# Banded attention with the two key blocks packed into one tile: a step of a two-block transformer forward pass

## The chip, the cores and the metric

The kernel runs on 1 core of one Trainium2 chip. The metric is the device time of one execution in microseconds (us).

## What is computed

The program is one forward pass over 512 tokens of width 1024 in float32: a SwiGLU, a gated linear attention, a cross-attention, another SwiGLU, then a differential attention with a pooling mixer, a convolutional GLU, a sliding-window attention, and a second convolutional GLU. The change lies in the sliding-window attention alone. Per block of 128 queries the reference does:

```python
C_Q_HEADS, C_KV_HEADS, C_HEAD_DIM, C_WINDOW, QBLK = 16, 2, 64, 128, 128
a_idx = jnp.arange(QBLK)[:, None]
j_idx = jnp.arange(2 * QBLK)[None, :]        # the previous and the own key block
rel = QBLK + a_idx - j_idx
alibi = -slopes[:, :, None, None] * rel.astype(jnp.float32)
def block(args):
    qi, i = args
    ...
    key_pos = (i - 1) * QBLK + j_idx
    valid = (rel >= 0) & (rel < C_WINDOW) & (key_pos >= 0)
    bias = jnp.where(valid, alibi, MASK_VALUE)
    s = jnp.einsum('bqhgd,bkhd->bhgqk', qi.astype(jnp.float32), kb) * scale + bias
    m = jnp.maximum(jnp.max(s, axis=-1, keepdims=True), sink)
    p = jnp.exp(s - m)
    denom = jnp.sum(p, axis=-1, keepdims=True) + jnp.exp(sink - m)
    return jnp.einsum('bhgqk,bkhd->bqhgd', p / denom, vb)
```

A window of 128 over two blocks of 128 keys leaves two triangles: query a sees the keys j > a of the previous block and the keys j <= a of its own. Each key column is thus valid in exactly one of the two blocks for a given query.

## The kernel before

All weights stream through the chip in units of 1024 columns (8 tiles of 128x128). A float32 matrix product is made of three products of float32r parts: each unit is split into an upper half (`w_hi`, ScalarE, L180) and a lower half (`w_lo`, GpSimd, L191), and `products` (L238 to L240) multiplies upper by upper, upper by lower and lower by upper. GpSimd lowers the units in the order of the stream. SyncE loads unit u into one of 4 slots when unit u - 4 has been lowered; the upper half of unit u is made when unit u - 4 has been multiplied.

The class `WindowAttention` (L2164) is one stage. Its units are k, q0, q1, v, q2 to q7 and 8 output units. It runs 16 steps, n = 0 to 15: 4 groups of 4 heads times 4 query blocks (i = n mod 4). A step with i = 0 has one key block, the 12 others have two. Per step the work passes through these functions:

- `scores(n)` (TensorE, L2287): 4 products, one for each head, 128 or 256 key columns, into banks 2 and 3 or 4 and 5.
- `maxima(n)` (VectorE): a 4-element COPY of the sinks (L2476, for i < 2 alone), 4 instructions that scale a head's scores and add the bias (L2480), and one maximum over the 4 heads (L2485).
- `exps(n)` (ScalarE, L2392): 4 exponentials with their sums.
- `share(n)` (VectorE, L2493): the reciprocals of the sums.
- `divide(n)` (GpSimd, L2551): 4 multiplications of p by the shares, one for each head.
- `turn_p(n)` (TensorE, L2301): a 128x128 transpose for each head and key block, 8 in a step with two blocks, into banks 6 and 7, both of them for each n.
- `copy_turned(n)` (ScalarE, L2402): one copy for each bank into `p_turned`.
- `values(n)` (TensorE, L2314): the products with v, then, in six of the steps (`FILLED`), some products of the output projection (2 or 4 tiles).
- `upper(n)` (ScalarE, L2409) and `lower(n)` (VectorE, L2503, and L2502 in the `FILLED` steps): the two parts of the result, which free its bank.

Every engine runs its instructions in program order, and the orders are written out by hand. TensorE's is, per step n: scores(n + 2), a projection of q4, q5, q6 or q7 if n is 1, 3, 5 or 7, values(n - 3), turn_p(n - 1), and query statistics (L2271, two columns each) at n = 1, 5, 9. VectorE's is maxima(n + 1), share(n), lower(n - 4), the reading of a new projection (L2459). ScalarE's is copy_turned(n - 2), upper(n - 4), exps(n + 1), squares, upper halves of weights. GpSimd's is divide(n) and at n = 1, 3, 5, 7 one lower half (L191); after step 15 it lowers what is left, first the output unit 3. The tail of TensorE is:

```python
for n in range(self.STEPS):
    ...
    if n >= self.STEPS - 2:
        self.out.tensor_part(n - (self.STEPS - 2), self.EARLY[n - (self.STEPS - 2)])
values(last - 2); turn_p(last); values(last - 1)
self.out.tensor_part(2, self.EARLY[2])
self.out.tensor_part(3, self.EARLY[3])
values(last)
```

`tensor_part(3, ...)` is 18 long products with output unit 3 and waits for its lower half. `own(engine, instruction, sem, value)` lets the engine wait for its own instruction. `Turns` hands two banks of PSUM round.

## Time and profile before

| what | value |
|---|---|
| median of 3 runs | 2185.52 us (2184.82 to 2185.82) |
| profiled execution | 2183.24 us |
| its span, first to last instruction | 2181.4 us |
| mean granted TensorE clock | 0.998 |
| busy: TensorE, GpSimd, VectorE, ScalarE | 2161.9, 945.5, 943.0, 853.5 us |
| first score product to last product with v (L2287, L2314) | 1692.2 to 1789.8 us |

In the profile PE is TensorE (PEld its weight loads), DVE is VectorE, ACT is ScalarE, POOL is GpSimd and SP is SyncE. Times in the rows are in us from the span's start, where not marked otherwise; L12 is line 12 of the kernel. A PE matmul's record overlaps the next one's, so the chain's pieces show its pace better than the durations do. "[0.42 <-ACT x]" is idle time of the engine before an instruction and who ended it.

### The profile page before, as it was taken

To read this page: it belongs to the slowest core of one execution; us is meant where nothing else is said; L and a number is where in the kernel's file an instruction comes from. 1 tells how busy PE (TensorE), PEld (TensorE's weight loads), DVE (VectorE), ACT (ScalarE), POOL (GpSimd) and SP (SyncE) were. 2 spreads that over 40 slices of the span, in tenths; PEclk is the share of its full clock that TensorE was granted. 3 is DMA by queue.
4 is the path that set the end of the run, shared out by engine and by line. 5 is a ranking of instruction groups with operands and counts; after the bars stand their busy time and mean duration, and the time that the engine had idled before them with its cause. 6 is when DMAs were issued, how large, how long until landed. Compare 5 with 4: busy or idle time off the path is not lost.

```text
span 2181.4 us, 29042 instructions
## 1 busy us (share of the span) xinstructions
PE 2161.9 (99%) x10378; PEld 1783.7 (82%) x10378; DVE 943.0 (43%) x1304; ACT 853.5 (39%) x1265; POOL 945.5 (43%) x457
## 2 busy tenths in 40 slices
PE   8999999999999999999999999999999999999999
PEld 7888887788888888888887778888888778888887
DVE  6222222555556622222326956555322666555400
ACT  5222222423444432223334644444323665444421
POOL 3444444433382444444442344444544435444443
PEclk9999999999999999999999999999999999999999
DMA  5333333222352233233342123333333103333332
GB/s 189 98 96 96 96 106 113 78 78 68 106 159 74 71 112 96 96 96 99 106 136 58 40 87 97 96 96 96 108 108 132 50 29 107 97 96 98 97 112 78
DMA packets 58974, 210.26 MB, mean 96 GB/s; under 512 B 6800, under 2 KB 7568, under 8 KB 58512
## 3 DMA queue, kind: packets, MB, share of 16 engines
q1 hardware_dynamic: 57024, 202.33, 29.9%
q10 hardware_dynamic: 1872, 6.83, 0.8%
q8 instruction: 55, 0.90, 0.2%
q14 instruction: 23, 0.19, 0.0%
HBM read 207.05 MB, written 2.10 MB: 96 GB/s over the span
## 4 chain that ended last, share of the span: by engine, by line
PE 95%; DVE 3%; ACT 1%; issue 0%; DMA 0%; SPq 0%; DVEq 0%; ACTq 0%
PE psum L238 29%; PE psum L240 29%; PE psum L239 29%; PE psum L262 1%; PE psum L264 1%; PE psum L263 1%; PE psum L1779 0%; PE psum L2287 0%; PE psum L2301 0%; ACT swa_p L2392 0%; PE psum L2314 0%; PE psum L869 0%; PE psum L876 0%; DVE xattn_mem_lo L1574 0%; DMA w_raw<-in_stream 0%
## 5 line engine op out<-in xcount | busy, mean ns | idle before, releaser
L191 POOL TENSOR_TENSOR w_lo<-w_raw,w_hi 128x1024 fp32r<-128x1024 f32 x375 | 905.4, 2422 | 1133.4 <-ACT w_hi L180 1133.1
L238 PE MATMUL psum<-x_hi,w_hi 128*128 128x512 f32 x1816 | 712.7, 392 | 8.3 <-DVE x_lo L301 6.8
L240 PE MATMUL psum<-x_hi,w_lo 128*128 128x512 f32 x1816 | 707.9, 390 | 0.0
L239 PE MATMUL psum<-x_lo,w_hi 128*128 128x512 f32 x1816 | 707.7, 390 | 0.0
L180 ACT ACTIVATE w_hi<-w_raw 128x1024 fp32r<-128x1024 f32 x378 | 393.2, 1053 | 520.5 <-PE psum L240 490.3
L238 PEld LDWEIGHTS psum<-x_hi,w_hi 128*128 128x128 f32 x1816 | 340.9, 188 | 85.8 <-issue 11.8
L240 PEld LDWEIGHTS psum<-x_hi,w_lo 128*128 128x128 f32 x1816 | 340.8, 188 | 72.5
L239 PEld LDWEIGHTS psum<-x_lo,w_hi 128*128 128x128 f32 x1816 | 341.1, 188 | 71.2 <-issue 0.2
L285 DVE SCALAR_TENSOR_TENSOR x<-psum,x 128x512 f32<-128x512 f32 x64 | 44.3, 691 | 365.9 <-PE psum L240 365.3
L238 PE MATMUL psum<-ffn_hidden_hi,w_hi 128*128 128x512 f32 x352 | 136.9, 389 | 0.0
L239 PE MATMUL psum<-ffn_hidden_lo,w_hi 128*128 128x512 f32 x352 | 136.9, 389 | 0.0
L238 PE MATMUL psum<-glu_hidden_hi,w_hi 128*128 128x512 f32 x352 | 136.9, 389 | 0.0
L239 PE MATMUL psum<-glu_hidden_lo,w_hi 128*128 128x512 f32 x352 | 136.9, 389 | 0.0
L240 PE MATMUL psum<-ffn_hidden_hi,w_lo 128*128 128x512 f32 x352 | 136.9, 389 | 0.0
L240 PE MATMUL psum<-glu_hidden_hi,w_lo 128*128 128x512 f32 x352 | 136.9, 389 | 0.0
L592 ACT ACTIVATE ffn_hidden_hi<-row_d 128x512 f32 (+1 forms) x44 | 27.8, 632 | 225.2 <-DVE row_d L651 225.2
L640 DVE TENSOR_TENSOR row_d<-psum,rstd 128x512 f32<-128x512 f32 x44 | 30.4, 692 | 192.5 <-PE psum L240 192.4
L301 DVE SCALAR_TENSOR_TENSOR x_lo<-x,columns,x_hi 128x512 fp32r<-128x512 f32 x56 | 89.9, 1612 | 47.2 <-ACT x_hi L334 47.2
L640 DVE TENSOR_TENSOR row_b<-psum,rstd 128x512 f32<-128x512 f32 x44 | 30.4, 691 | 129.1 <-PE psum L240 129.1
L586 ACT ACTIVATE row_d<-row_b,columns 128x512 f32<-128x512 f32 x44 | 36.0, 819 | 126.6 <-DVE row_b L640 126.6
L238 PEld LDWEIGHTS psum<-ffn_hidden_hi,w_hi 128*128 128x128 f32 x352 | 66.1, 188 | 13.8
L239 PEld LDWEIGHTS psum<-glu_hidden_lo,w_hi 128*128 128x128 f32 x352 | 66.1, 188 | 13.8
(352 smaller groups left out, 2594.7 us busy)
## 6 DMA issues: line engine op xcount, KB each, us to landing
w_raw<-in_stream SPq DMA_DIRECT2D x378, 512.0 KB, 3.6
swa_bias<-in_swa_bias ACTq DMA_DIRECT2D x1, 2048.0 KB, 8.3
out<-x SPq DMA_DIRECT2D x8, 256.0 KB, 4.5
ab_bias<-in_ab_bias ACTq DMA_DIRECT2D x1, 1792.0 KB, 7.3
x<-in_x_in SPq DMA_DIRECT2D x5, 256.0 KB, 7.4
xattn_mem<-in_mem ACTq DMA_DIRECT2D x1, 1024.0 KB, 5.1
x<-in_x_in ACTq DMA_DIRECT2D x3, 256.0 KB, 5.4
w_raw<-in_stream SPq DMA_DIRECT2D x2, 256.0 KB, 3.8
```

Source lines behind the costliest of these rows:

```text
L180: act.activation(self.w_hi[:, place % SPLIT_SLOTS, :], self.w_raw[:, place % RAW_SLOTS, :], ACT.Copy).then_inc(self.w_hi_ready, 1)
L191: pool.tensor_tensor(self.w_lo[:, split, :], self.w_raw[:, raw, :], self.w_hi[:, split, :].bitcast(F32), ALU.subtract).then_inc(self.w_lo_ ...
L238: pe.matmul(out, w_hi, hi[:, k0 + j, :], start=first and j == order[0], stop=False)
L239: pe.matmul(out, w_hi, lo[:, k0 + j, :], start=False, stop=False)
L240: mm = pe.matmul(out, w_lo, hi[:, k0 + j, :], start=False, stop=last and j == order[-1])
L262: pe.matmul(out, hi[:, k, rows], w_hi, start=start, stop=False, skip_group_check=True)
L263: pe.matmul(out, hi[:, k, rows], w_lo, start=False, stop=False, skip_group_check=True)
L285: own(dve, dve.scalar_tensor_tensor(c.x[:, m, :], y, factor, c.x[:, m, :], ALU.mult, ALU.add), c.x_updated, self.done(m))
L301: dve.scalar_tensor_tensor(c.x_lo[:, m, :], c.x[:, m, :], self.gain_column(m), c.x_hi[:, m, :].bitcast(F32), ALU.mult, ALU.subtract).then_ ...
L586: act.activation(out[:], row[:, PAD:PAD + T], ACT.Identity, bias=self.table(f"f_conv_b{self.conv}", f, part * FT), scale=self.table(f"f_co ...
L592: act.activation(self.tile(self.h_hi, f), self.row3(c.row_d), ACT.Copy).then_inc(self.hidden_hi_ready, 1)
L640: own(dve, dve.tensor_tensor(up_row, up_bank, c.rstd[:], ALU.mult), self.up_scaled, f + (self.done + 1))
```

## The change

For a step with two key blocks, both blocks' scores are still computed. Then VectorE selects in PSUM: where the key index is above the query index it copies the previous block's score over the own block's (two `copy_predicated`, each waited for). From there one tile of 128 keys per head carries both triangles through bias, maximum, exponential, division, transpose and copy. The bias table and the arrays `s` and `p` are packed the same way. The division is one GpSimd instruction for 4 heads instead of four. A step's four transposes go to one bank, and the steps alternate between banks 6 and 7. After the copy, GpSimd takes the turned tile apart (`part`): it multiplies by a 0/1 mask for the previous block's triangle and subtracts that from the tile for the own block's. `values(n)` waits for it. GpSimd does part(n - 2) behind divide(n), and part(14) and part(15) behind the loop, all ahead of the units that are lowered after it. Of `values`, the number of products stays.

```diff
-    END = 2 * P + 1
+    END = P + 1
...
-            self.bias = sb("bias", [P, 16, 2 * P])
+            self.bias = sb("bias", [P, 17, 2 * P])
             self.s, self.p = sb("s", [P, 2, 4, self.END]), sb("p", [P, 3, 4, self.END])
-            self.p_turned = sb("p_turned", [P, 2, 4, 2, P])
+            self.p_turned = sb("p_turned", [P, 2, 2, 4, P])
...
-            self.sums, self.shares = sb("sums", [P, 2, 4]), sb("shares", [P, 2, 4])
+            self.sums, self.shares = sb("sums", [P, 2, 4]), sb("shares", [P, 2, 4, 1])
             self.qk_gain, self.eps64 = sb("qk_gain", [P, 1]), sb("eps64", [P, 1])
+            self.earlier_key, self.earlier_turned = self.bias[:, 16:17, 0:P], self.bias[:, 16:17, P:2 * P]
...
-        return ([i - 1, i], 0) if i else ([0], P)
+        return [i - 1, i] if i else [0]
+
+    @staticmethod
+    def parted(n):
+
+        return 2 * (n - n // TB)
...
         def turn_p(n):
 
-            blocks, first = self.keys(n)
-            pe.wait_ge(self.p_ready, 4 * n + 4)
-            if n >= 1:
-                pe.wait_ge(self.p_copied, 2 * n)
+            pe.wait_ge(self.p_ready, n + 1)
+            if n >= 2:
+                pe.wait_ge(self.p_copied, n - 1)
             for head in range(4):
-                for b in range(len(blocks)):
-                    at, source = (head % 2 * 2 + b) * P, first + b * P
-                    mm = pe.transpose(c.psum[:, 6 + head // 2, at:at + P], self.p[:, n % 3, head, source:source + P],
-                                      c.ident[:])
+                mm = pe.transpose(c.psum[:, 6 + n % 2, head * P:(head + 1) * P], self.p[:, n % 3, head, 0:P], c.ident[:])
             mm.then_inc(self.p_turned_done, 1)
 
         def values(n):
 
-            blocks, _ = self.keys(n)
-            pe.wait_ge(self.p_copied, 2 * n + 2)
+            blocks = self.keys(n)
+            pe.wait_ge(self.p_copied, n + 1)
+            if len(blocks) > 1:
+                pe.wait_ge(self.p_parted, self.parted(n))
             bank = turns.take(pe, f"values{n}")
             for head in range(4):
                 t, half = divmod(head, 2)
                 rows = slice(HALF * half, HALF * half + HALF)
                 for b, block in enumerate(blocks):
                     mm = pe.matmul(bank[rows, t * P:(t + 1) * P], self.v[:, block, rows],
-                                   self.p_turned[:, n % 2, head, b, :], start=b == 0, stop=b == len(blocks) - 1)
+                                   self.p_turned[:, n % 2, len(blocks) - 1 - b, head, :], start=b == 0,
+                                   stop=b == len(blocks) - 1)
...
         def exps(n):
-            _, first = self.keys(n)
             act.wait_ge(self.max_ready, n + 1)
             if n >= 3:
                 act.wait_ge(self.p_turned_done, n - 2)
             for head in range(4):
-                act.activation(self.p[:, n % 3, head, first:self.END], self.s[:, n % 2, head, first:self.END], ACT.Exp,
+                act.activation(self.p[:, n % 3, head, :], self.s[:, n % 2, head, :], ACT.Exp,
                                bias=self.negated[:, n % 2, head:head + 1],
                                accum_out=self.sums[:, n % 2, head:head + 1]).then_inc(self.exp_done, 1)
 
         def copy_turned(n):
-            blocks = len(self.keys(n)[0])
             act.wait_ge(self.p_turned_done, n + 1)
             if n >= 2:
                 act.wait_ge(self.values_done, n - 1)
-            for half in range(2):
-                act.activation(self.p_turned[:, n % 2, 2 * half:2 * half + 2, 0:blocks, :],
-                               c.bank(6 + half).rearrange("p (h b q) -> p h b q", h=2, b=2)[:, :, 0:blocks, :], ACT.Copy
-                               ).then_inc(self.p_copied, 1)
+            act.activation(self.p_turned[:, n % 2, 0, :, :].rearrange("p h q -> p (h q)"), c.bank(6 + n % 2), ACT.Copy
+                           ).then_inc(self.p_copied, 1)
...
         def maxima(n):
 
             g, i = divmod(n, TB)
-            blocks, first = self.keys(n)
-            width = len(blocks) * P
             if n >= 2:
                 dve.wait_ge(self.exp_done, 4 * (n - 1))
             if i < 2:
-                chain.own(dve, dve.tensor_copy(self.s[:, n % 2, :, 2 * P], c.column("c_sinks", 4 * g, 4)))
+                chain.own(dve, dve.tensor_copy(self.s[:, n % 2, :, P], c.column("c_sinks", 4 * g, 4)))
             dve.wait_ge(self.scores_done, n + 1)
+            banks = [c.bank(2 + n % 2 * 2 + half).rearrange("p (t b k) -> p t b k", t=2, b=2) for half in range(2)]
+            if i:
+                for bank in banks:
+                    chain.own(dve, dve.copy_predicated(
+                        bank[:, :, 1, :], self.earlier_key.bitcast(I32).to_broadcast([P, 2, P]), bank[:, :, 0, :]))
             for head in range(4):
                 t, half = divmod(head, 2)
                 dve.scalar_tensor_tensor(
-                    self.s[:, n % 2, head, first:2 * P], c.psum[:, 2 + n % 2 * 2 + half, t * 2 * P:t * 2 * P + width],
+                    self.s[:, n % 2, head, 0:P], banks[half][:, t, min(i, 1), :],
                     self.q_rstd[:, 2 * g + t, 2 * i + half:2 * i + half + 1],
-                    self.bias[:, 4 * g + head, first:2 * P], ALU.mult, ALU.add).then_inc(self.scores_read, 1)
+                    self.bias[:, 4 * g + head, (0 if i else P):(P if i else 2 * P)], ALU.mult, ALU.add
+                    ).then_inc(self.scores_read, 1)
             dve.wait_ge(self.scores_read, 4 * n + 4)
-            own(dve, dve.tensor_reduce(self.negated[:, n % 2, :], self.s[:, n % 2, :, first:self.END], AX.X, ALU.max,
+            own(dve, dve.tensor_reduce(self.negated[:, n % 2, :], self.s[:, n % 2, :, :], AX.X, ALU.max,
                                        negate=True), self.max_ready, n + 1)
 
         def share(n):
 
             dve.wait_ge(self.exp_done, 4 * n + 4)
             if n >= 2:
-                dve.wait_ge(self.p_ready, 4 * (n - 1))
-            own(dve, dve.reciprocal(self.shares[:, n % 2, :], self.sums[:, n % 2, :]), self.shares_ready, n + 1)
+                dve.wait_ge(self.p_ready, n - 1)
+            own(dve, dve.reciprocal(self.shares[:, n % 2, :, 0], self.sums[:, n % 2, :]), self.shares_ready, n + 1)
...
         def divide(n):
-            _, first = self.keys(n)
             pool.wait_ge(self.shares_ready, n + 1)
-            for head in range(4):
-                p = self.p[:, n % 3, head, first:2 * P]
-                pool.tensor_scalar(p, p, self.shares[:, n % 2, head:head + 1], 1.0, ALU.mult, ALU.mult
-                                   ).then_inc(self.p_ready, 1)
+            p = self.p[:, n % 3, :, 0:P]
+            pool.tensor_tensor(p, p, self.shares[:, n % 2, :, :].to_broadcast([P, 4, P]), ALU.mult
+                               ).then_inc(self.p_ready, 1)
+
+        def part(n):
+
+            if n % TB == 0:
+                return
+            pool.wait_ge(self.p_copied, n + 1)
+            now, earlier = self.p_turned[:, n % 2, 0, :, :], self.p_turned[:, n % 2, 1, :, :]
+            own(pool, pool.tensor_tensor(earlier, now, self.earlier_turned.to_broadcast([P, 4, P]), ALU.mult),
+                self.p_parted, self.parted(n) - 1)
+            pool.tensor_tensor(now, now, earlier, ALU.subtract).then_inc(self.p_parted, 1)
 
         u = self.unit("q3") + AHEAD + 1
         for unit in range(self.pool_first(), u):
             c.lower(pool, unit, unit)
         for n in range(self.STEPS):
             divide(n)
+            if n >= 2:
+                part(n - 2)
             for t in self.PROJECTED.get(n, []):
                 c.lower(pool, u, u)
                 u += 1
+        part(self.STEPS - 2)
+        part(self.STEPS - 1)
...
-    window = query + P - np.arange(2 * P)[None, :]
-    window = np.where((window >= 0) & (window < 128), window, MASKED).astype(np.float32)
+    key = np.arange(P)[None, :]
+    earlier = key > query
+    distance = np.concatenate([np.where(earlier, query + P - key, query - key),
+                               np.where(earlier, MASKED, query - key)], 1).astype(np.float32)
     heads = [t + 8 * half for t in range(8) for half in range(2)]
-    swa_bias = np.stack([-np.float32(2.0 ** (-8.0 * (h + 1) / 16)) * window for h in heads], 1).astype(np.float32)
+    swa_bias = [-np.float32(2.0 ** (-8.0 * (h + 1) / 16)) * distance for h in heads]
+    swa_bias = np.stack(swa_bias + [np.concatenate([earlier, earlier.T], 1)], 1).astype(np.float32)
```

## Rows read from the trace of the kernel before

**Rows 1.** The page: busy time by engine, and the chain's shares by engine.
```profile
PE 2161.9 (99%) x10378; PEld 1783.7 (82%) x10378; DVE 943.0 (43%) x1304; ACT 853.5 (39%) x1265; POOL 945.5 (43%) x457
...
PE 95%; DVE 3%; ACT 1%; issue 0%; DMA 0%; SPq 0%; DVEq 0%; ACTq 0%
```

**Rows 2.** Groups of lines, 1690 to 1800 us: busy us, mean ns | idle before, releaser.
```profile
L2551 POOL TENSOR_SCALAR swa_p<-swa_p,swa_shares 128x256 f32<-128x256 f32 x48 | 22.2, 485 | 22.3 <-DVE swa_shares L2493 22.3
...
L2480 DVE SCALAR_TENSOR_TENSOR swa_s<-psum,swa_q_rstd,swa_bias 128x256 f32<-128x256 f32 x48 | 19.9, 478 | 0.6 <-PE psum L2287 0.2
...
L2301 PE MATMUL psum<-ident,swa_p 128*128 128x128 f32 x112 | 16.2, 287 | 1.0 <-ACT swa_p_turned L2402 1.0
L2485 DVE TENSOR_REDUCE swa_negated<-swa_s 128x4 f32<-128x1028 f32 x12 | 14.7, 1224 | 0.4
...
L2402 ACT ACTIVATE swa_p_turned<-psum 128x512 f32<-128x512 f32 x24 | 12.8, 583 | 10.7 <-PE psum L2301 10.7
...
L2480 DVE SCALAR_TENSOR_TENSOR swa_s<-psum,swa_q_rstd,swa_bias 128x128 f32<-128x128 f32 x16 | 4.5, 345 | 0.1
...
L2485 DVE TENSOR_REDUCE swa_negated<-swa_s 128x4 f32<-128x516 f32 x4 | 2.8, 692 | 0.1
```

**Rows 3.** The chain that ended last, 1700 to 1795: start us, us, what.
```profile
1710.00 1.02 PE psum L2301 x8
...
1730.37 0.59 PE psum L2301 x4
...
1735.03 1.90 PE psum L2301 x8
...
1743.80 0.70 DVE swa_q L2459
```

**Rows 4.** Windows: length, busy us of each engine, granted clock, DMA share, GB/s.
```profile
1730.00:1740.00 10.00, 10.00 (x76) 8.32 (x73) 6.67 (x17) 8.95 (x25) 5.70 (x9) 0.83 0.17 54
1743.80:1788.70 44.90, 43.37 (x380) 35.50 (x378) 29.49 (x65) 30.25 (x92) 16.30 (x33) 1.00 0.09 25
...
1743.80:1768.94 25.14, 24.53 (x240) 20.32 (x239) 22.43 (x49) 21.16 (x64) 8.40 (x20) 1.00 0.08 22
```

**Rows 5.** Groups of lines by form, the whole span; columns as in rows 2.
```profile
L191 POOL TENSOR_TENSOR w_lo<-w_raw,w_hi 128x1024 fp32r<-128x1024 f32 x375 | 905.4, 2422 | 1133.4 <-ACT w_hi L180 1133.1
...
L1096 DVE COPY_PREDICATED mix_att<-mix_masks,psum 128x512 f32<-128x512 int32 x8 | 5.9, 738 | 0.3
...
L2145 POOL TENSOR_TENSOR row_e<-row_b 128x512 f32<-128x512 f32 x4 | 4.4, 1103 | 0.3
```

**Rows 6.** Timeline of VectorE: start us, us, line, operation, [idle before <-releaser].
```profile
1718.61 1.19 DVE L2476 COPY swa_s<-columns 128x4 f32<-128x4 f32 x1
...
1755.98 0.43 DVE L2503 TENSOR_TENSOR swa_mixed_lo<-psum,swa_mixed_hi 128x256 fp32r<-128x256 f32 x1 [0.32 <-ACT swa_mixed_hi L2409]
...
1760.61 0.42 DVE L2502 TENSOR_TENSOR x<-psum,x 128x256 f32<-128x256 f32 x1 [1.07 <-ACT swa_mixed_hi L2409]
...
1768.76 0.18 DVE L2493 RECIPROCAL swa_shares<-swa_sums 128x4 f32<-128x4 f32 x1
```

**Rows 7.** Timeline of GpSimd, two of the lower halves of weights.
```profile
1717.41 2.37 POOL L191 TENSOR_TENSOR w_lo<-w_raw,w_hi 128x1024 fp32r<-128x1024 f32 x1 [1.55 <-ACT w_hi L180]
...
1777.17 2.39 POOL L191 TENSOR_TENSOR w_lo<-w_raw,w_hi 128x1024 fp32r<-128x1024 f32 x1
```

**Rows 8.** Timeline of TensorE, 1770 to 1789.
```profile
1770.08 1.11 PE L2314 MATMUL psum<-swa_p_turned,swa_v 128*64 128x128 f32 x16 [0.50 <-DVE swa_mixed_lo L2503]
...
1776.11 1.06 PE L2301 MATMUL psum<-ident,swa_p 128*128 128x128 f32 x8 [0.42 <-ACT swa_p_turned L2402]
...
1780.91 1.09 PE L2301 MATMUL psum<-ident,swa_p 128*128 128x128 f32 x8
...
1784.51 0.39 PE L238 MATMUL psum<-swa_mixed_hi,w_hi 128*128 128x512 f32 x1
...
1788.68 1.14 PE L2314 MATMUL psum<-swa_p_turned,swa_v 128*64 128x128 f32 x16
```

14 lines of the change are left out of this document (7 added, 7 removed).

## The prediction, made before the changed kernel was run

> **What bounds the kernel now.** The page comes first. TensorE (PE) is busy for 99% of the span and makes up 95% of the chain that ended last [rows 1]; all else is cover. The change touches one stage, so its worth has to be read there. The groups of lines of that stretch [rows 2] give the duration of each form. The chain [rows 3] shows what sets the pace: up to the last query projection it is PE, piece after piece. At 1743.80 it passes to VectorE (DVE) and ScalarE (ACT), the scaling of q7 (L2459) and the biasing of the scores (L2480). From there to 1776 the softmax and PE are nearly tied. The windows say how nearly: from 1743.8 to 1788.7 PE worked 43.37 of 44.90 us, so it idled 1.53 us [rows 4]. The same view has the one stretch of this stage at a lower clock, 0.83 from 1730 to 1740 (its two levels are 2.4 and 1.2 GHz). There 8 transposes took 1.90 us where 8 others took 1.02 [rows 3].
>
> Say n for the step (16 of them; 12 have two key blocks), and give all times in the clock of before, with the end of the projection of q7 (1743.8) as the common point. Two sums follow: how much earlier that point comes, and how much longer or shorter the rest is.
>
> **Up to the end of q7.** turn_p(1), (2), (3) and (5) lie ahead of it with 8 transposes each, and each keeps 4. Eight take 1.02 us, four 0.59 [rows 3]. That gives 0.43 to 0.51 for four fewer; I take half of 1.02, 0.51, as the 0.59 holds the change from another operand, which stays. turn_p(5) ran at the lower clock, 1.90, and saves 0.95 if that stretch comes again. Sum: 3 x 0.51 + 0.95 = 2.5 us earlier. PE has its work in hand here (a projection lies in every second step up to n = 7), so the new GpSimd (POOL) work of these steps is covered by projections of 24 long matmuls; without them it would show as below.
>
> **DVE after q7.** Each wide step's `maxima` loses 4 x (478 - 345) ns in L2480 and 1224 - 692 ns in L2485, 1.06 us together [rows 2]. It gains two COPY_PREDICATED over 256 elements. No row has that form. The nearest is the same instruction over 512 elements, PSUM source and spread mask, at 738 ns [rows 5]. The L2480 forms grow by 133 ns over 128 elements, so halving 512 takes off 266 ns: 0.47 us each, 1.0 us for two with the gaps. So DVE is where it was: -0.06 us a step. Both bounds stay: 0.74 each (nothing is saved by the halving, +0.54 a step) and 0.345 each (the 128-wide form's price, -0.25 a step).
>
> The 4-element COPY of the sinks (L2476) is moved against other work too. At step 5 it took 1.19 us and ended with the POOL subtraction that ran from 1717.41 to 1719.78 [rows 6, 7]. POOL will be busy much more, so such copies wait more often. I charge 0.8 for that of n = 13 (it falls into part(9)'s first product) and nothing for n = 12, whose copy waited already; the bounds are 0 and one POOL product, 1.1, each. This is the one place where the Trainium skill says the same in another form: "GPSIMD Engine Reference", section 1 (Specifications), lists contention with DVE instructions that use both ports or read two SBUF inputs. The added COPY_PREDICATED reads one SBUF operand, so by that rule it does not contend; the trace's 738 ns has hardly any spread to object.
>
> What ACT gives back: its exps have 129 columns instead of 257, and a step has one copy of 583 ns instead of two [rows 2]. So DVE's waits of 0.32 and 1.07 us for ACT (L2503, L2502) go [rows 6]. DVE to the end of share(13), at 1768.94 before [rows 6]: -1.39 for these waits, -0.30 for five wide maxima, +0.80 for the COPY: 0.9 earlier, at 1768.1.
>
> **POOL.** The division is one tensor_tensor of 512 elements. The pooling stage has that form (L2145) at 1.10 us [rows 5], against 4 x 485 ns now. `part` is two more of them, the second waiting for the first: 2.2 us. So a step's POOL work goes from 1.9 to 3.3 us, and p_parted(n) stands behind divide(n+2). From share(n+2) to parted(n): handover 0.1, division 1.1, part 2.2, handover 0.1 = 3.5 us. The handovers are an estimate, from the gaps between a share and its division. Below, one product could cost 0.97 (two of today's 485 ns), above 1.21 (half of L191's 2422). A rule speaks against the change: the same page of the Trainium skill, section 4.1 (Engine selection), wants two-input work on VectorE, as GpSimd is about 2x slower there. Its 4497 ns for 2048 elements (section 3.1) makes 1.12 us for 512, an estimate; the row agrees within 0.1, and by the page the sum would be 0.1 higher.
>
> **PE after q7.** It arrives at values(n) sooner but must now wait for part(n). values(6) is the first (share(8) ends late, behind the q7 scaling and maxima(9)), and 9, 10 and 11 follow. These waits don't add up: each is against DVE's clock, so the last decides. values(11) starts at share(13) + 3.5 = 1768.1 + 3.5 = 1771.6, where it was 1770.08 [rows 8]: +1.5.
>
> From there PE loses turn_p(13), (14), (15), 3 x 0.51 = 1.5, and the wait of 0.42 at 1776.11 [rows 8], which was for a ScalarE copy out of the one pair of banks; the banks now alternate.
>
> **The tail.** This is where the moved work bites. The last POOL instruction of the stage that PE needs is the lower half of output unit 3 (L191). It started at 1777.17 right after divide(15) and ended 5 us ahead of its use at 1784.51 [rows 7, 8]. Now part(13), (14), (15) stand ahead of it. turn_p(15) ended at 1782.0 [rows 8]; it now ends at 1782.0 + 1.5 - 1.5 - 0.4 = 1781.6. Copy 0.1 + 0.6: 1782.3. part(15) 2.2: 1784.5. L191 2.4: 1786.9. PE would be at `tensor_part(3)` at 1784.5 - 0.4 = 1784.1. So it waits 2.9, and values(15), at 1788.68 before, follows at once. The queue behind: units 4 to 7 of the output, which need the slot that output unit 0 frees behind values(15), so no one else is late.
>
> **Sum.** -2.5 + 1.5 - 1.5 - 0.4 + 2.9 = 0.0 us. The profiled execution took 2183.24 us (span 2181.4, 1.8 around it), 2.3 under the median of the runs, 2185.52; the sum moves both alike. After values(15) the kernel is as before. Forecast 2185.6 us.
>
> **Rivals.**
> *PE alone sets the end (faster).* 12 x 0.51 + 0.44 (the slow turn) = 6.6, and the 1.5 of idle, 8.1 us in all, minus the tail's 2.9 which no earlier wait removes: -5.2, 2180.3 us. It needs share(13) before 1766.2, two microseconds sooner than DVE's rows allow. For it: ACT and DVE both have slack that a coarse walk misses. Against: DVE worked 22.43 of 25.14 us from 1743.8 to share(13) [rows 4].
> *VectorE's selection costs its upper bound (slower).* At 0.74 each, five wide maxima up to share(13) are 2.7 us later, and all of it goes through to values(11): 2188.3 us. It is no change that can be told, unless POOL is at 1.21 too (5 instructions, +0.6).
> *The clock falls (slower).* In the stretch of 1730 to 1740 the group of 16 value products and that of 8 transposes followed a run of two-column matmuls. 0.83 over 10 us is 1.7 us of full clock lost. Now PE does less per microsecond and idles up to 2.9 us at a time. Three more such stretches (+5.1, 2190.7 us) decide for slower; a stretch that ends ahead of a wait for POOL costs nothing. "TensorE: Matmul & The Clock Gate", Part 1, of the Trainium skill has the clock gated by TensorE's recent activity; the 0.83 fits it, but the trace also kept 1.00 through all 1.53 us of idle.
> *The change does not do what it says:* the waits for parted never come late, as POOL lies idle half the stage, and the 3.5 us lie within the two steps between share(n+2) and values(n). That gives the first rival again.
>
> **How the numbers follow.** A measurement here tells 0.2%, 4.4 us. The balance, with its bounds from single terms, has 0.68. PE alone has 0.11 (0.10 of it faster). VectorE or GpSimd at the upper bound has 0.11 (0.07 of it slower). The clock has 0.10, all slower, plus 0.03 for both at once. So faster 0.10, same 0.70, slower 0.20. The range goes from PE alone, 2180.3, rounded down, to the upper bounds of DVE and POOL with one slow stretch: 2185.6 + 2.7 + 0.6 + 1.7 = 2190.6, rounded. The likeliest case alone: 2183.5 to 2188.5.
>
> **What will show it.** PE: 64 transposes for 112. A wait of some 2.9 us ahead of `tensor_part(3)` with L191 on POOL as releaser, and waits of values(6), (9), (10) and (11) for POOL. POOL products near 1.1 us, 40 of 512 elements (16 + 24). COPY_PREDICATED at 0.47 us, 24 times. q7's scaling about 2.5 us earlier. The prediction fails if DVE reaches share(13) far from 1768.1 on this clock, or if the granted clock has more than one slow stretch.

## The result, and the profile after

The changed kernel takes 2190.65 us (median of 9 runs, 2188.62 to 2192.44). The kernel before takes 2184.1 beside it (9 runs, 2180.98 to 2185.82). The ratio is 1.003, interval 1.0021 to 1.004: the change costs 6.55 us. The forecast was 2185.6, no change, with a range up to 2190.5; the time lies 5.05 us above the one and 0.15 above the other. In truth the miss is 6.5 us: the forecast added its 0.0 to 2185.52, and before took 1.4 us less than that in these 9 runs. The profiled execution of the changed kernel is its longest, 2192.44 us; that of before took 2183.24. Of the runs of the edits below, one (of the sinks' instruction, 3106.7 us at a clock of 0.652) is a slow one, and the ratios leave it out.

The stage of the change begins at 1692.2 us in the profile of before and at 1694.3 here, though the products ahead of it are the same. Over the sixteen profiles it begins between 1691.3 and 1695.4, in that of the kernel before with the sinks' instruction alone changed at 1694.5. So places in two profiles are compared by their distance from the first score product of each (L2287 in before, L2293 here).

The page of the changed kernel, as in [rows 1]: TensorE is as full as before, and the chain runs through it.

```profile
span 2190.7 us, 28927 instructions
...
PE 2163.9 (99%) x10330; PEld 1784.2 (81%) x10330; DVE 941.3 (43%) x1328; ACT 844.8 (39%) x1249; POOL 963.9 (44%) x433
...
PE 95%; DVE 3%; ACT 1%; issue 0%; POOL 0%; DMA 0%; SPq 0%; DVEq 0%; ACTq 0%
```

Its groups of lines by form, 1690 to 1800 us, beside [rows 2]:

```profile
L2484 DVE SCALAR_TENSOR_TENSOR swa_s<-psum,swa_q_rstd,swa_bias 128x128 f32<-128x128 f32 x64 | 18.0, 346 | 0.6
...
L2554 POOL TENSOR_TENSOR swa_p<-swa_p,swa_shares 128x512 f32<-128x512 f32 x16 | 16.7, 1041 | 25.1 <-DVE swa_shares L2498 25.1
...
L2563 POOL TENSOR_TENSOR swa_p_turned<-swa_p_turned,swa_bias 128x512 f32<-128x512 f32 x12 | 15.5, 1290 | 3.5 <-ACT swa_p_turned L2404 3.5
L2565 POOL TENSOR_TENSOR swa_p_turned<-swa_p_turned 128x512 f32<-128x512 f32 x12 | 15.4, 1280 | 0.9
...
L2490 DVE TENSOR_REDUCE swa_negated<-swa_s 128x4 f32<-128x516 f32 x16 | 11.1, 692 | 0.5
L2304 PE MATMUL psum<-ident,swa_p 128*128 128x128 f32 x64 | 10.6, 290 | 0.0
L2480 DVE COPY_PREDICATED psum<-swa_bias,psum 128x256 f32<-128x256 int32 x24 | 10.3, 428 | 1.0 <-PE psum L2293 0.2
L2404 ACT ACTIVATE swa_p_turned<-psum 128x512 f32<-128x512 f32 x16 | 9.5, 592 | 20.3 <-PE psum L2304 20.3
...
L2475 DVE COPY swa_s<-columns 128x4 f32<-128x4 f32 x8 | 4.1, 508 | 0.4 <-DVE swa_q_rstd L2464 0.2
```

The parts are all there: 64 transposes for 112, 24 selections of 428 ns (forecast 470), maxima at 692, one copy a step. The GpSimd division took 1041 ns, but the two products of `part` took 1290 and 1280. The last row is the sinks' COPY of four elements, 508 ns in the mean, which the forecast charged in one place only.

Its waits, 1685 to 1800 us (total, times, longest), only those of TensorE:

```profile
PEld psum L2318 <- ACT swa_p_turned L2404: 4.1, 6, 1.7
PEld psum L238 <- POOL w_lo L191: 3.5, 1, 3.5
...
PE psum L238 <- POOL w_lo L191: 3.0, 1, 3.0
...
PE psum L2318 <- issue: 2.2, 1, 2.2
PE psum L2318 <- ACT swa_p_turned L2404: 2.2, 2, 1.4
...
PE psum L2293 <- DVE swa_s L2484: 1.3, 1, 1.3
```

There are three places. First the scores of step 7 (L2293), which wait 1.3 us for VectorE to read those of step 5 out of the same banks; the forecast has no such wait. Second the value products (L2318) of steps 6, 10 and 11. Their releaser is given as "issue" or the ScalarE copy, but each time `part` on GpSimd ended 0.1 us ahead of them, as the timeline shows below for step 6. Third `tensor_part(3)` behind L191, as forecast.

The first place, in the timeline of 1716 to 1727 us:

```profile
1717.50 1.30 POOL L2563 TENSOR_TENSOR swa_p_turned<-swa_p_turned,swa_bias 128x512 f32<-128x512 f32 x1
...
1718.88 1.28 POOL L2565 TENSOR_TENSOR swa_p_turned<-swa_p_turned 128x512 f32<-128x512 f32 x1
...
1720.12 2.36 POOL L191 TENSOR_TENSOR w_lo<-w_raw,w_hi 128x1024 fp32r<-128x1024 f32 x1
1720.27 2.23 DVE L2475 COPY swa_s<-columns 128x4 f32<-128x4 f32 x1
...
1724.64 1.14 PE L2293 MATMUL psum<-swa_k,swa_q 64*128 64x256 f32 x8 [1.30 <-DVE swa_s L2484]
```

Counted from the first score product (1692.18 before, 1694.30 here), this L191 began at 25.2 us in before, after 1.55 us of idle time for its upper half [rows 7], and the COPY for step 5 met it at 26.4 and took 1.19 us [rows 6]. Now the upper half is there earlier, but `part(1)` stands ahead, and L191 begins at 25.8; the COPY comes at 26.0, as TensorE is ahead. So it takes 2.23 us, until L191 has ended at 1722.48. All of step 5's softmax stands behind that COPY, and scores(7) need the banks that this softmax reads (the expectation of the sinks' run calls them scores(6)). Without `part` (the second experiment) L191 begins at 24.6 and the COPY takes 1.05 us, so `part(1)` pushes L191 by 1.2 us. The window of the 50 us up to q7's scaling has the bill: at a full clock TensorE worked 48.45 of them. The 1.55 us of idle time are the 1.30 ahead of scores(7) and 0.26 ahead of a product (L238) behind it.

```profile
1694.30:1744.30 50.00, 48.45 (x317) 38.50 (x318) 32.04 (x81) 32.30 (x98) 29.23 (x21) 1.00 0.18 53
```

The second and third place, rows from the timelines of 1747 to 1758 and of 1785 to 1800 us:

```profile
1748.16 0.18 DVE L2498 RECIPROCAL swa_shares<-swa_sums 128x4 f32<-128x4 f32 x1
...
1748.41 1.04 POOL L2554 TENSOR_TENSOR swa_p<-swa_p,swa_shares 128x512 f32<-128x512 f32 x1 [3.13 <-DVE swa_shares L2498]
...
1749.41 1.27 POOL L2563 TENSOR_TENSOR swa_p_turned<-swa_p_turned,swa_bias 128x512 f32<-128x512 f32 x1
...
1750.76 1.27 POOL L2565 TENSOR_TENSOR swa_p_turned<-swa_p_turned 128x512 f32<-128x512 f32 x1
...
1752.13 1.78 PE L2318 MATMUL psum<-swa_p_turned,swa_v 128*64 128x128 f32 x16 [2.19 <-issue]
...
1787.05 1.29 POOL L2563 TENSOR_TENSOR swa_p_turned<-swa_p_turned,swa_bias 128x512 f32<-128x512 f32 x1 [1.72 <-ACT swa_p_turned L2404]
1788.41 1.27 POOL L2565 TENSOR_TENSOR swa_p_turned<-swa_p_turned 128x512 f32<-128x512 f32 x1
1789.64 2.34 POOL L191 TENSOR_TENSOR w_lo<-w_raw,w_hi 128x1024 fp32r<-128x1024 f32 x1
...
1792.04 0.50 PE L238 MATMUL psum<-swa_mixed_hi,w_hi 128*128 128x512 f32 x1 [3.04 <-POOL w_lo L191]
...
1794.10 0.63 PE L239 MATMUL psum<-swa_mixed_lo,w_hi 128*128 128x512 f32 x1
...
1797.96 1.14 PE L2318 MATMUL psum<-swa_p_turned,swa_v 128*64 128x128 f32 x16
```

share(8) ends at 1748.34 and `part(6)` at 1752.03, so the path takes 3.7 us; share(13) to values(11) takes 3.83. In the tail three pieces of GpSimd work stand ahead of L191, and TensorE waits 3.04 us. Behind that wait a 512-column product takes 0.63 us instead of 0.39. The 18 products up to values(15) take 5.92 us, for 4.17 before [rows 8]. The windows behind the two waits give the granted clock, the third number from the right:

```profile
1752.13:1763.90 11.77, 11.77 (x76) 10.67 (x78) 6.27 (x19) 7.15 (x22) 5.49 (x5) 0.56 0.01 2
1792.04:1797.96 5.92, 5.92 (x19) 4.43 (x19) 0.00 (x0) 0.00 (x0) 0.00 (x0) 0.71 0.33 89
```

0.56 over 11.77 us is 5.2 us of full clock lost, 0.71 over 5.92 is 1.7. One stretch at the 1.2 GHz level loses 1.7 us in before [rows 4], so these are as much as four of them. Stretches of this kind move from run to run. Over its 9 runs the mean granted clock is 0.996 with the change; the runs of before beside the experiments have 0.998. By their clocks the runs of the changed kernel order themselves: 2192.1 us at 0.995, 2190.7 at 0.996, 2189.0 at 0.997, 2188.6 at 0.998. At 0.998 before has 2184.2 (60 runs beside the experiments). So about 4.4 of the 6.6 us are there at an equal clock, and some 2.2 go with the lower clock. That is rough: one run only of the changed kernel had 0.998, and a thousandth of the clock, to which it is given, is itself 2.2 us.

### The profile page after: what moved, and what is told of

Its sections match the earlier page's. It is cut to its first block, busy times and chain, and to the rows that moved or that the text cites. A ratio compares the mean times of both kernels' runs of the same rounds, so it can differ in the third digit from the quotient of the medians.

```text
span 2190.7 us, 28927 instructions
## 1 busy us (share of the span) xinstructions
PE 2163.9 (99%) x10330; PEld 1784.2 (81%) x10330; DVE 941.3 (43%) x1328; ACT 844.8 (39%) x1249; POOL 963.9 (44%) x433
## 4 chain that ended last, share of the span: by engine, by line
PE 95%; DVE 3%; ACT 1%; issue 0%; POOL 0%; DMA 0%; SPq 0%; DVEq 0%; ACTq 0%
PE psum L238 29%; PE psum L240 29%; PE psum L239 29%; PE psum L262 1%; PE psum L264 1%; PE psum L263 1%; PE psum L2318 1%; PE psum L1779 0%; PE psum L2293 0%; PE psum L2277 0%; PE psum L869 0%; PE psum L876 0%; DVE xattn_mem_lo L1574 0%; PE psum L2304 0%; PE psum L1799 0%
## 5 line engine op out<-in xcount | busy, mean ns | idle before, releaser
L191 POOL TENSOR_TENSOR w_lo<-w_raw,w_hi 128x1024 fp32r<-128x1024 f32 x375 | 904.8, 2420 | 1128.6 <-ACT w_hi L180 1128.4
L238 PE MATMUL psum<-x_hi,w_hi 128*128 128x512 f32 x1816 | 713.7, 393 | 8.3 <-DVE x_lo L301 7.0
L238 PEld LDWEIGHTS psum<-x_hi,w_hi 128*128 128x128 f32 x1816 | 341.4, 188 | 86.5 <-issue 11.9
L238 PE MATMUL psum<-ffn_hidden_hi,w_hi 128*128 128x512 f32 x352 | 136.9, 389 | 0.0
L238 PE MATMUL psum<-glu_hidden_hi,w_hi 128*128 128x512 f32 x352 | 136.9, 389 | 0.0
L238 PEld LDWEIGHTS psum<-glu_hidden_hi,w_hi 128*128 128x128 f32 x352 | 66.1, 188 | 13.8
L239 PEld LDWEIGHTS psum<-ffn_hidden_lo,w_hi 128*128 128x128 f32 x352 | 66.1, 188 | 13.8
```

The costliest lines, as they stand in the source:

```text
L191: pool.tensor_tensor(self.w_lo[:, split, :], self.w_raw[:, raw, :], self.w_hi[:, split, :].bitcast(F32), ALU.subtract).then_inc(self.w_lo_ ...
L238: pe.matmul(out, w_hi, hi[:, k0 + j, :], start=first and j == order[0], stop=False)
L239: pe.matmul(out, w_hi, lo[:, k0 + j, :], start=False, stop=False)
```

## The experiments

Each is an edit of the changed kernel unless it says otherwise. "Against before" is the ratio to runs of the kernel before beside it, and the changed kernel's 1.003 is what it has to be seen with. Each ratio is known to about 0.001, so a difference of two of them to about 3 us (an estimate from their intervals).

**The tail.** One L191 is moved ahead of the division of step 15.

```diff
-            for t in self.PROJECTED.get(n, []):
+            for t in self.PROJECTED.get(n, [3] if n == self.STEPS - 2 else []):
                 c.lower(pool, u, u)
```

> The changed kernel, with GpSimd's lower half of output unit 3 (L191) moved ahead of divide(15), where it no longer stands behind part(13), part(14) and part(15). In the changed kernel TensorE waited 3.04 us for it (with its weight load 3.4 us), and the 18 products behind the wait took 5.9 us where they took 4.2 before. Theory clock (the waits also cost granted clock): 3.4 + 1.7 = about 5 us less than the changed kernel, so 1 to 2 us above the kernel before. Theory waits (only the idle time counts): about 3.2 us less. Rival (the next instruction takes the wait over, values(15) for part(15)): nothing. part(15) ended at 1789.7 and values(15) can't start before 1793, so I expect no such wait.

2186.34 us, against before 1.001 (1.0001 to 1.0019): 4.3 us less than the changed kernel. The wait is gone. In its timelines L191 is done ahead of the division of step 15, and the 18 products run at a full clock, like this one:

```profile
1775.47 2.38 POOL L191 TENSOR_TENSOR w_lo<-w_raw,w_hi 128x1024 fp32r<-128x1024 f32 x1
...
1788.56 0.39 PE L239 MATMUL psum<-swa_mixed_lo,w_hi 128*128 128x512 f32 x1
```

The wait itself is 3.0, so the 4.3 hold about 1.3 more than it. From values(11) to values(15) this profile has 4.9 us less than the second one of the changed kernel (below), 16.9 for 21.8: the wait of 3.04 and 1.75 of slow products. A slow stretch at 1770 us, ahead of values(11), takes 0.7 of it back.

**No separation.** `part` and its wait are left out; both value products read the packed tile.

```diff
-                                   self.p_turned[:, n % 2, len(blocks) - 1 - b, head, :], start=b == 0,
+                                   self.p_turned[:, n % 2, 0, head, :], start=b == 0,
...
-            if n >= 2:
-                part(n - 2)
```

> The changed kernel without the part step: GpSimd takes nothing apart, and both products with the values read the packed tile, so the output leaves out the separation of the two triangles. Everything else stays (selection on VectorE, four transposes, one division). It tells what the packing is worth if taking apart were free. Theory of the recorded forecast's rival (TensorE alone sets the pace): 6.6 us of transposes and 1.5 us of waits less than before, so about 8 us below the kernel before, 14 us below the changed one. Theory that VectorE's steps set the pace after q7: about 4 us below the kernel before. If it is not faster than the kernel before, then the part step is not the cause.

2178.80 us, against before 0.9974 (0.9963 to 0.9984). So packing by itself is worth 5 us (5.7 by the ratio), and the separation costs 11.8. That it meets the -5.2 of the forecast's first rival is chance: in the -5.2 the tail's 2.9 are taken off, and here there is no such wait, so that rival says -8.1. That is too high. TensorE has one wait of 0.26 us left in this profile, and at an equal clock its stage is 6.6 us shorter than before (88.2 us for 94.8, both with their one slow stretch of 1.7 taken off). Two rows of its timeline serve the comparison above; its first score product is at 1694.63:

```profile
1719.26 2.37 POOL L191 TENSOR_TENSOR w_lo<-w_raw,w_hi 128x1024 fp32r<-128x1024 f32 x1 [1.38 <-ACT w_hi L180]
...
1720.60 1.05 DVE L2473 COPY swa_s<-columns 128x4 f32<-128x4 f32 x1
```

**The clock behind values(6).** Ten products whose result is not used fill the wait.

```diff
+            bank = turns.take(pe, f"values{n}")
+            if n == 6:
+                for _ in range(10):
+                    pe.matmul(bank, c.x_hi[:, 0, 0:P], c.x_hi[:, 1, :], start=True, stop=True)
...
-            bank = turns.take(pe, f"values{n}")
```

> The changed kernel with ten 512-column products (0.23 us each) that nothing reads, placed ahead of values(6), where TensorE idled 2.19 us for GpSimd and the clock was at 0.50 from 1752.5 to 1763.7. Theory clock: the idle time let the clock fall; with the wait filled the stretch stays at 1.00 and 3 to 5 us come back (the query statistics alone took 3.41 us for 1.84). Theory sparse work (the clock falls from the small products around it, wait or not): no change in clock and time, within 1 us. Theory waits: no change either.

2190.20 us, against before 1.0027 (1.0016 to 1.0037), which is no gain. Its profile has a full clock behind values(6), but slow stretches at 1736 and 1791 us.

**The changed kernel again**, beside other runs, to see which waits and which slow stretches stay.

> The changed kernel itself, unaltered, beside the others of this call. The profile that stands for it was of an execution of 2192.44 us, the longest of nine, with a granted clock of 0.995. I expect about 2190.5 us, and a profile with one or two slow stretches fewer after the start of the stage, so that its distance from the first score product to values(15) is nearer to 101 to 102 us than to 103.7.

2190.62 us, against before 1.0034 (1.0021 to 1.0048). Its profiled run (2190.53 us, clock 0.997) has the tail's wait to the hundredth and the slow products behind it:

```profile
1790.11 0.50 PE L238 MATMUL psum<-swa_mixed_hi,w_hi 128*128 128x512 f32 x1 [3.04 <-POOL w_lo L191]
...
1791.60 0.63 PE L239 MATMUL psum<-swa_mixed_lo,w_hi 128*128 128x512 f32 x1
```

Behind values(6) its clock is full without any filling. So the long stretch at 1752 in the first profile is not what the change brings as a rule. Of the eight profiles that wait 2.07 to 2.19 us ahead of values(6), two are slow behind it. All four waits for `part` that were forecast are here: 2.09 us ahead of values(6), 0.69 ahead of values(9), 1.88 and 0.78 ahead of (10) and (11). From the first score product to values(15) it has 101.6 us, for 103.7 in the first profile and 96.5 before.

**The tail filled.** Fourteen such products ahead of `tensor_part(3)`.

```diff
         self.out.tensor_part(2, self.EARLY[2])
+        for _ in range(14):
+            pe.matmul(c.bank(5), c.x_hi[:, 0, 0:P], c.x_hi[:, 1, :], start=True, stop=True)
```

> The changed kernel with fourteen 512-column products that nothing reads (3.2 us) ahead of tensor_part(3), where TensorE waits 3.04 us (3.4 with its weight load) for GpSimd's L191. The wait itself stays. Theory clock: the idle time is what lets the clock fall behind it (the 18 products took 5.9 us for 4.2); filled, they run at full clock, 1.5 to 1.8 us less than the changed kernel. Theory waits: no change. Together with e1_tail (4.3 us less) this splits the tail into idle time and clock.

2189.92 us, against before 1.0027 (1.0015 to 1.004). In its profile the 14 cover the wait, and the 18 products take 4.3 us at a full clock. Timeline and window:

```profile
1786.47 3.34 PE L2363 MATMUL psum<-x_hi 128*128 128x512 f32 x14
1789.74 0.50 PE L238 MATMUL psum<-swa_mixed_hi,w_hi 128*128 128x512 f32 x1
...
1789.74:1794.04 4.30, 4.30 (x19) 3.30 (x18) 0.00 (x0) 0.00 (x0) 0.00 (x0) 1.00 0.37 122
```

The median has 0.7 of the 1.6 us that this run shows. The profiles of the other experiments say how often the slow clock comes. In all six that have the wait of 3.03 or 3.04 us (the two of the changed kernel, and those of values(6) filled, of the sinks' instruction, and of the two edits of the tile) there is a slow stretch within the wait or right behind it; from values(11) to values(15) five of them take 21.8 us, one 23.1. With this wait filled it is 20.2. Behind the shorter waits of 2.63 us (the order, below) and 1.70 us (one product, below) the clock is full. So the slow products are part of the price of this wait in this kernel.

**The order on GpSimd.** `part(n-2)` goes ahead of the division of step n.

```diff
-            divide(n)
             if n >= 2:
                 part(n - 2)
+            divide(n)
```

> The changed kernel with part(n-2) ahead of divide(n) on GpSimd. The copy that part(6) needs was ready at 1746.0, but part(6) stood behind divide(8), which began at 1748.41 because share(8) is late. Theory order: values(6) does not wait, the slow stretch behind it goes too: 2.2 + 3 to 4 us less. The tail keeps its 3.4 + 1.7 us. So 5 to 6 us less than the changed kernel. Rival: divide(n) is late now by up to 2.6 us, turn_p(n) and with it ScalarE's copies are late, and the wait moves from values to turn_p: within 1 us of the changed kernel.

2185.54 us, against before 1.0009 (1.0000 to 1.0018): 5.1 us less. share(n) comes late, behind the maxima of the next step, while the copy of step n-2 that `part` needs is often there already. The wait for L191 falls to 2.6, values(6) no longer waits, and values(9) waits 1.7. In the profile the stage takes 95.5 us with no slow stretch in it, for 98.2 in the second profile of the changed kernel once its two are taken off. So 2.8 of the 5.1 are seen at an equal clock.

**Both, order and tail.**

> Both reorderings of GpSimd's program at once: part(n-2) ahead of divide(n), and the lower half of output unit 3 ahead of the last parts. Alone they gave 5.1 and 4.3 us against the changed kernel. Theory places (two separate waits at two places): they add, 9.4 us less than the changed kernel, 2 to 3 us below the kernel before. Rival (the two relieve the same limit, VectorE's and GpSimd's pace after q7): no more than 1 us better than the better of them.

2181.82 us, against before 0.9993 (0.9984 to 1.0003): 8.1 us less than the changed kernel by the ratios and 8.8 by the medians, for 9.4 expected. That is 3.5 us or more better than either alone, so the two add up within the noise.

**One product for a part.** With the packed weights w, the earlier ones e and the difference of the value blocks, v_now times (w - e) plus v_earlier times e is v_now times w plus (v_earlier - v_now) times e. The difference is made once, and the subtraction of each step goes.

```diff
+                    v = self.v_step[:, blocks[0], rows] if b else self.v[:, blocks[-1], rows]
...
-            pool.tensor_tensor(now, now, earlier, ALU.subtract).then_inc(self.p_parted, 1)
...
+        pool.tensor_tensor(self.v_step[:], self.v[:, 0:TB - 1, :], self.v[:, 1:TB, :], ALU.subtract
+                           ).then_inc(self.p_parted, 1)
```

> The changed kernel with the order kept, but one GpSimd product for a part instead of two: the full turned tile multiplies the own block's v, and the previous block's triangle multiplies the difference of the two blocks' v, which is made once. Part falls from 2.65 to 1.3 us. Theory GpSimd's path sets values(6), (10), (11) and the tail: each wait is 1.35 us shorter, the tail's 1.35 for part(15), sum 2.5 to 4 us less than the changed kernel. Rival (the granted clock alone, which falls wherever TensorE idles at all): under 1 us less, as the waits stay in part.

2182.82 us, against before 0.9993 (0.9984 to 1.0003): 8 us less where 2.5 to 4 were expected. It shortens both GpSimd's queue ahead of L191 and the path to the values. L191 begins at 24.6 us from the first score product, as without `part`, the COPY of step 5 takes 1.05 us, and scores(7) do not wait. In the profile the stage takes 94.0 us, with no slow stretch, so 4.2 of the 8 are seen at an equal clock. The tail's wait is down to 1.7:

```profile
PE psum L238 <- POOL w_lo L191: 1.7, 1, 1.7
```

**The sinks' instruction.** The COPY becomes a maximum over one element, which writes the same four numbers.

```diff
-                chain.own(dve, dve.tensor_copy(self.s[:, n % 2, :, P], c.column("c_sinks", 4 * g, 4)))
+                chain.own(dve, dve.tensor_reduce(self.s[:, n % 2, :, P], c.column("c_sinks", 4 * g, 4).rearrange(
+                    "p (h k) -> p h k", k=1), AX.X, ALU.max))
```

> The changed kernel with the 4-element COPY of the sinks made by a maximum over one element (a form of VectorE whose duration has no spread in the traces). In the changed kernel the COPY of step 5 took 2.23 us until GpSimd's L191 ended, and TensorE waited 1.3 to 1.9 us for scores(6) behind it. Theory port (the COPY needs what GpSimd holds): the instruction takes 0.2 us everywhere, TensorE does not wait at 1724, 1 to 2 us less than the changed kernel. Rival (the wait is a semaphore or something else that GpSimd's end releases): the new form takes as long, no change.

2186.76 us, against before 1.0014 (1.0005 to 1.0024): 3.9 us less by the medians, 3.5 by the ratios, where 1 to 2 were expected. Its timeline still has L191 running when the instruction comes, and the instruction no longer waits for it:

```profile
1720.67 2.36 POOL L191 TENSOR_TENSOR w_lo<-w_raw,w_hi 128x1024 fp32r<-128x1024 f32 x1
...
1721.36 0.16 DVE L2475 TENSOR_REDUCE swa_s<-columns 128x4 f32<-128x4 f32 x1
1721.56 0.89 DVE L2481 COPY_PREDICATED psum<-swa_bias,psum 128x256 f32<-128x256 int32 x2
```

A window of 49 us up to q7's scaling has no idle TensorE left:

```profile
1695.00:1744.00 49.00, 49.00 (x323) 38.78 (x321) 29.70 (x82) 32.15 (x98) 29.53 (x21) 1.00 0.19 55
```

From the first score product to q7's scaling it takes 48.30 us, against 50.01 with the COPY. That is 1.7. Another 0.7 is the COPY of n = 13, where VectorE sets the pace: from q7's scaling to share(13) it is 24.3 us in the second profile of the changed kernel and 23.6 in that of sinks and tail together (below). The other 1.1 to 1.5 us lie in no profile, and they are less than the noise of the ratios.

**The same edit in the kernel before.**

> The kernel before with the sinks' COPY made by the maximum over one element, as in e8_sink. In its trace the COPY took 1.19 us once, 0.45 twice, 0.17 else, and TensorE waited nowhere behind it. So 0 to 1 us less than the kernel before. If it gains as much as the changed kernel did from it (4 us), then the COPY's wait has nothing to do with the change.

2184.95 us, against before 1.0003 (0.9994 to 1.0012). It gives nothing there: the COPY's wait was harmless before and is a cost of the change.

**Sinks and tail together.**

> The changed kernel with the two terms mended that the forecast had too small: the lower half of output unit 3 ahead of divide(15), and the sinks' COPY as a maximum over one element. Theory two causes: -4.3 and -3.9 add up, 8 us less than the changed kernel, 1 us below the kernel before. Rival one cause (both take away a slow stretch of the same kind, that comes back elsewhere): 4 to 6 us less, still 1 to 3 us above the kernel before.

2181.57 us, against before 0.9987 (0.9978 to 0.9996). By the ratios that is 9.4 us less than the changed kernel, for 4.4 and 3.5 alone: they add, and the 1.5 left over are within the noise.

**Why 1.28 us for a product?** Two edits of the tile, each in a run of its own: its two halves 16 columns further apart, and the subtraction over one dimension of 512 instead of 4 x 128.

```diff
-            self.p_turned = sb("p_turned", [P, 2, 2, 4, P])
+            turned = sb("p_turned", [P, 2, 2, 4 * P + PAD])
...
+            flat = self.p_turned[:, n % 2, :, :, :].rearrange("p b h q -> p b (h q)")
+            pool.tensor_tensor(flat[:, 0, :], flat[:, 0, :], flat[:, 1, :], ALU.subtract).then_inc(self.p_parted, 1)
```

> The changed kernel with the two halves of the turned tile 16 columns further apart, so that GpSimd's two operands no longer lie exactly 512 columns (2 KB) from each other. Both products of part took 1.28 us where the division, also of 512 elements, took 1.04. Theory address (equal low address bits of the operands cost): L2566, the subtraction, falls to about 1.04, and the time by 1 us. Rival (two full inputs cost 1.28, the division reads only one): no change in either product.

> The changed kernel with part's subtraction written over one free dimension of 512 instead of 4 by 128. The row that the forecast used (L2145, 1.10 us) had one free dimension. Theory shape: the subtraction falls from 1.28 to 1.04 to 1.10 us, and the time by about 1 us (five of them lie on the path by the forecast's count). Rival: no change in the product, so the price comes from what the operands are, not from their shape.

2189.26 us (1.003, 1.0018 to 1.0041) and 2190.11 us (1.0024, 1.0014 to 1.0034). The subtraction stays at 1277 and at 1278 ns:

```profile
L2566 POOL TENSOR_TENSOR swa_p_turned<-swa_p_turned 128x512 f32<-128x512 f32 x12 | 15.3, 1277 | 0.9
```

```profile
L2566 POOL TENSOR_TENSOR swa_p_turned<-swa_p_turned 128x512 f32<-128x512 f32 x12 | 15.3, 1278 | 0.9
```

Neither distance nor shape is the reason. Nor is work of VectorE beside it: in the tail of the changed kernel the subtraction of 1788.41 took 1.27 us while VectorE did nothing from 1788.35 on.

**All four edits**: tail, order, one product, the maximum.

> All four together: both reorderings, one product for a part, the sinks by a maximum. The kernel without the part step was 5.0 us below the kernel before; this one does a part at half its price off the path, so it can come near that or, with the sinks' wait gone, pass it: 4 to 6 us below the kernel before. If VectorE's pace after q7 is the limit instead, it stays at about 2 us below.

2177.99 us (10 runs), against before 0.9971 (0.9961 to 0.998): 6.3 to 6.6 us faster than the kernel before, 12.7 faster than the change alone. Of this stage's waits, TensorE's matmuls have none for GpSimd left. The page's busy time is 2158.5 us for 2163.9:

```profile
span 2176.3 us, 28916 instructions
...
PE 2158.5 (99%) x10330; PEld 1780.1 (82%) x10330; DVE 938.5 (43%) x1328; ACT 843.0 (39%) x1249; POOL 949.6 (44%) x422
```

## Why the prediction was wrong

**The step that failed** is in "Up to the end of q7": "the new GpSimd (POOL) work of these steps is covered by projections". `part(1)` was covered, but it pushed L191 by 1.2 us (25.8 us from the first score product, for 24.6 without `part`) into the sinks' COPY of step 5, and this COPY is on VectorE, in front of everything of its step. The forecast had all the pieces: it named this very COPY at 1.19 us, its end with L191, and said that such copies would wait more often. It then charged 0.8 us at n = 13, behind q7, and nothing in front. The copy of n = 13 took 0.18 us in the first profile and 0.88 in the second, so that charge was fair; that of step 5 took 2.23 and 2.22. With the maximum in its place the distance to q7's scaling is 1.7 us shorter, and the kernel 3.5 to 3.9 us faster, of which the 0.7 at n = 13 were in the forecast. The same edit gives nothing in the kernel before. The other term that failed is the tail's, below.

**The gain up to q7.** Forecast 2.5 us earlier; measured 1.6 in the first profile (50.01 us from the first score product, for 51.62) and 0.1 in the second (51.51). The first has no slow stretch here, before and the second have one, of 1.7 us each. So at an equal clock nothing was gained: 50.0 and 49.8 us for 49.9. Nearly all of the miss of 2.4 is in three parts. The COPY took 1.5 to 1.7 (48.30 us with the maximum). Four transposes took 0.59 us, as in before, so each of the four groups gained 0.43 and not 0.51: 0.3. The third is the extra 0.44 that the forecast took for turn_p(5) at the lower clock. Every slow stretch in these profiles loses 1.7 us of full clock or a multiple of it, so fewer transposes in one did not make it cheaper.

**VectorE after q7: right.** From q7's scaling to share(13) before had 24.96 us, and the forecast made it 0.9 shorter, 24.1. The second profile of the changed kernel has 24.3 (the first has 27.84, with the long slow stretch in there). The selections took 428 ns for 470. VectorE's upper bound, the second rival, is out.

**GpSimd: the mechanism right, the price too low.** The term "`part` is two more of them" was priced at 1.10 us each, from L2145, with 1.21 as the upper bound. They take 1.28 to 1.29, above the bound; the division takes 1.04. The page "GPSIMD Engine Reference" of the Trainium skill, section 3.1, gives one rate for two-input work, an estimate of 1.12 here; the measured 1.04 and 1.28 lie on both sides of it, so these decide. The path became 3.83 for 3.5. From q7's scaling to values(11) before had 26.28 us; the forecast's +1.5 makes 27.8, the second profile has 28.33. values(6), (10) and (11) waited in both profiles, (9) in the second, as forecast. That half of this path can be saved, and what it is worth (8 us with the queue's effects), the one-product form shows. The order costs 5: the forecast saw that "p_parted(n) stands behind divide(n+2)", and took it as given.

**The tail: right place, right size of wait, price too low.** Forecast 2.9 (its own times, 1786.9 - 1784.1, give 2.8), found 3.04 in both profiles. That agreement is in part luck: part(15) took 2.6 us for 2.2, and TensorE came 0.3 later than forecast. Its removal gives 4.3. The term was a sum of waits only, and it is the second one that failed: the products behind the wait ran at the 1.2 GHz level for part of their way (5.92 us for 4.17), so the tail cost 4.8 us in the profiles and not 2.9. "TensorE: Matmul & The Clock Gate", Part 1, of the Trainium skill gates the clock by recent activity. The traces agree: six of six profiles are slow behind the wait of 3.04 us, and with the wait filled the clock stayed full. The medians of the filled tail (0.7 us less) do not settle the 1.75.

**The clock.** The third rival, "three more such stretches (+5.1, 2190.7)", gives the measured time and had 0.10. In the profiled run it is literally so: the loss of four stretches for one. But it is not the whole cause in the median: at an equal clock about 4.4 of the 6.6 us remain, and the second profile has 5.1 us in the stage with one stretch more than before, the one behind the tail's wait. Filling the waits gave nothing that could be told in the medians. The clock is an addition of some 2.2 us. Why the mean clock is lower with the change is settled for the tail only; the profiles of the order, of one product and of sinks and tail together have no slow stretch in the stage, those of the changed kernel as many as four and two, but that of the tail alone has two as well, and no experiment varied the clock alone.

**The sum again**, in distances of the second profile, which has one slow stretch up to q7, as before has, and one in the tail. First score product to q7's scaling: forecast -2.5, measured -0.1 (51.51 for 51.62). To values(11): forecast +1.5, measured +2.05. To values(15): forecast -1.5 - 0.4 + 2.9 = +1.0, measured +3.2 (21.8 for 18.6), of which 1.75 are the slow products. That makes +5.1 for 0.0 in the stage: 2.4 missed up to q7, 0.5 by GpSimd's products, 2.2 in the tail. The other 1.4 of the 6.55 us of the medians are not located; the first profile has +7.2 in the stage. (The chances given to the forecast's cases add up to 1.03; the 0.10, 0.70 and 0.20 do not.) Without the clock: the six profiles of the changed kernel and of its variants that changed nothing have 96.4 to 98.6 us from the first score product to values(15) once 1.7 is taken off for each slow stretch, before and its variant with the maximum 94.8 and 95.0. So 1.4 to 3.8 us are left then. The low ones among the six have a slow stretch that ended ahead of a wait and cost less than its 1.7, as the forecast had said of such stretches.

## What to carry to other kernels

Work that is moved to an idle engine has to be walked past everything queued behind it there, and then past every small instruction of other engines that meets the displaced piece; "covered" must be shown for each of them, not for the moved work alone. Price more than the wait where TensorE waits: here 3.04 us of idle time brought 1.75 of slow products. Compare two profiles from the start of the stage, not from the start of the span, which differed by 2.1 us here. If a moved step is too long, ask whether linearity lets a constant operand carry part of it (the difference of the value blocks), and queue first what has its inputs first.

## What the runs showed of the hardware

A four-element fp32 COPY on VectorE between SBUF tiles, started while a GpSimd product ran, ended with that product, after 2.23 us; a maximum over one element, with the same four numbers, took 0.16 us beside the same product, and in all eight places of its run. The other COPYs that met a GpSimd product (0.25 to 1.80 us long, where an undisturbed one takes 0.17) also ended within 0.1 us of its end, 0.88 us for n = 13 among them. The two COPY_PREDICATED that followed the maximum beside the same product took their usual 428 ns each. "GPSIMD Engine Reference", section 1, of the Trainium skill names contention with VectorE's two-port mode, and "VectorE: DVE Perf Modes", "The perf-mode tier table", puts `tensor_copy` of fp32 in SBUF at 2x and `tensor_reduce` at 1x only; both runs agree.

A GpSimd tensor_tensor over 512 fp32 elements took 1.28 to 1.29 us with two inputs of that kind in `part`, 1.04 in the division (one input spread from 4 elements), whatever the distance or shape of the tiles. The product with the spread mask took 1.29 too, and the pooling stage's L2145, with two full inputs as well, 1.10 [rows 5]. So neither a spread operand nor the number of full inputs explains it alone; this stays open.
